# A hybrid encoder layer on eight cores: half of a parked tensor returned block by block, rotations cut in four, and the next job's rows four places behind the output

## The chip, the cores and the metric

The program runs on the 8 cores of one Trainium2 chip. Each core works alone on its own share of the tokens; no core waits for another. The metric is the device time of the slowest core, in microseconds. The profiled execution is read on its slowest core, core 0.

## The reference

One encoder layer is applied to eight sequences of 4096 tokens and one of 16384, with 1024 channels, in float32. Cut to what matters:

```python
def encoder_layer(x, ...):
    z = rms_norm(x, norm_pre) @ w_in            # 1024 -> 3584
    q, k, v, g_attn, c_a, c_b, g_conv = split(z)
    q, k = rope_partial(q), rope_partial(k)     # 16 of 64 channels of a head are rotated
    # three centred windows: 128 keys by 1, 128 keys by 4, 128 keys by 16; one softmax over them
    attn = dilated_mixture_attention(q, k, v) * silu(g_attn)
    # a * sigmoid(b), depthwise conv of width 31, LayerNorm, silu, 512x512
    conv = conformer_conv(c_a, c_b, ...) * silu(g_conv)
    y = concatenate([attn, conv]) @ w_out       # 1024 -> 1024
    return x + rms_norm(y, norm_post)
```

## The kernel before

Each core does three jobs of 2048 query tokens, with 1024 tokens of context on each side. A job passes through these stages, one after the other, and only its two ends overlap with the neighbours:

- **Input rows.** `a_step(job, n)` loads a tile of 128 rows of x, ScalarE squares it, VectorE scales it (`norm_rows`, which waits for `ld_x`), TensorE transposes it and VectorE copies it into `hT` (`evict_rows`). Job 1 has 20 such tiles and job 2 has 24. At n = 2 the rotation tables are built as well (`rope_tables`).
- **Convolution branch**, `c1` to pointwise. It ends in `catC` (2 MB, bf16), half of the input of the output projection. The same memory (`CH`) is wanted as an accumulator in the attention, so `catC` is written to device memory (`parkd`) before it and read back after it. A semaphore `ld_park` tells that it is back.
- **Attention.** Four passes `hp` (a pair of heads each) of 24 steps, numbered N = 24 hp + n. In a step TensorE computes `scores`, ScalarE takes exp, VectorE multiplies by a mask (line 1202), and TensorE computes `weighted_values`. Steps 0 to 7 of a pass use far keys and are collected in `acc` (line 1097). Steps 8 to 23 make four blocks of four steps (middle and near keys), and at each block's end VectorE adds `acc` and the bank into `fin`, of which there are three (line 1105).
- **The inverse chain.** For each block, SyncE gathers the denominators (lines 420 and 421), VectorE inverts them (line 1218), SyncE writes them to device memory (line 429) and reads them back spread over the partitions (line 437), and GpSimd multiplies gate and sums (lines 539 and 544, `normalise`) and signals `pool_cat`. The blocks share one buffer in device memory: the write of a block waits for the read of the block before it. The denominators of a block are gathered behind the inverse of an earlier block on SyncE's queue.
- **Beside it in the same steps**, keys and queries of the next pass are projected (`fill_plan`: so many half chunks of four matmuls per step), evicted by ScalarE (line 924), gathered by SyncE (line 404, `rope_gather`), rotated by VectorE (`rotate`, lines 1117 to 1125) and put back (line 413). This is done for two halves `bt` of the planes. Values are loaded from ScalarE's queue: `load_far` (line 930) at n = 12 for the next pass, `load_near` (lines 937 and 938) at n = 3.
- **Output rows.** `out_rows(job, t)` computes a tile of 128 output rows with 16 matmuls (line 662), t = 0 to 15. ScalarE squares it (line 900), VectorE scales it and adds the residual (lines 1228 to 1243), and GpSimd stores it (line 617). There are two staging buffers `ots`, so output t waits for the store of t - 2 (`st_y`). From its third to its last tile this stage is interleaved with the input rows of the next job: in place t stand `out_rows(t)` and `a_step(t)`. The next job's buffers lie where the attention keeps `fin`, so SyncE starts their loads after the last `pool_cat`.

Each engine's program is written out in order by hand; nothing reorders it. Semaphores connect the engines. GpSimd's own order is: the last `normalise`, then all 16 stores, then the weights of the next job (line 510), which wait for the last two stores; a barrier of all engines (line 505 for GpSimd) closes the stage.

## Time and profile before

| | |
|---|---|
| median of 3 runs | 2080.46 us (2076.29 to 2128.49) |
| profiled execution, its own time | 2082.74 us |
| its span on core 0, the slowest | 2081.2 us |
| spans of the other cores | 2061.2 to 2074.0 us |
| granted TensorE clock, core 0 | 0.873 |
| busy: TensorE, VectorE, ScalarE, GpSimd | 72%, 50%, 41%, 18% |

No engine is busy all the time, so the table says only that the stages have different limits. The chain that ended last and the instructions in order of time, stage by stage, tell which wait counts where. On core 0 the attention of the three jobs lies at about 350 to 582, 1026 to 1268 and 1740 to 1972 us; behind each lies the output.

### The profile page before, as it was taken

What the parts mean: (1) busy time and instruction counts of PE and PEld (TensorE: products, weight loads), DVE (VectorE), ACT (ScalarE), POOL (GpSimd) and SP (SyncE); (2) the same over time, 40 slices, a digit from 0 to 9 for tenths busy, and PEclk for the clock granted to TensorE, in tenths of its full rate; (3) what the DMA queues carried; (4) which work ended last, traced back from release to release, by engine and by line L of the source; (5) the groups of instructions that cost most, each with busy time, mean ns of one, the idle gap of its engine ahead of it and who ended that gap; (6) DMA issues with size and microseconds to landing.
All of it is one profiled execution on the core that took longest, in us unless ns stands there. A gap on an engine that the chain in (4) does not pass through costs nothing.

```text
span 2081.2 us, 31161 instructions; the slowest of 8 cores (2061.2 to 2081.2 us)
## 1 busy us (share of the span) xinstructions
PE 1491.2 (72%) x10560; PEld 746.3 (36%) x10704; DVE 1042.0 (50%) x1512; ACT 859.2 (41%) x1342; POOL 376.8 (18%) x347
## 2 busy tenths in 40 slices
PE   1687898887524758789888862465878997877456
PEld 1343333444402323333344441232433343443322
DVE  5753521675707854353066561686635303665625
ACT  4532433555404533253255541453625334554422
POOL 0000310133320000022004333000001300233321
PEclk9999999989767867899989876796999999998878
DMA  7434335254245843342624334586422243443346
GB/s 182 127 52 92 69 79 132 68 120 112 66 147 165 269 111 52 60 93 68 149 63 117 105 81 121 186 265 162 91 58 60 69 120 74 104 110 91 80 164 203
DMA packets 189563, 235.98 MB, mean 113 GB/s; under 512 B 102496, under 2 KB 153312, under 8 KB 187872
## 3 DMA queue, kind: packets, MB, share of 16 engines
q1 hardware_dynamic: 110688, 127.01, 21.1%
q0 software_dynamic: 40848, 59.98, 14.6%
q10 hardware_dynamic: 37872, 46.99, 7.7%
q8 instruction: 90, 1.47, 0.3%
q14 instruction: 65, 0.53, 0.1%
HBM read 202.17 MB, written 50.53 MB: 121 GB/s over the span
## 4 chain that ended last, share of the span: by engine, by line
PE 42%; DMA 22%; DVE 13%; issue 9%; ACT 5%; POOLq 3%; SPq 3%; POOL 2%; DVEq 0%; ACTq 0%
PE psall L644 24%; DMA s_AR<-rnorm 11%; PE psall L674 5%; PE psall L711 4%; PE psall L772 3%; POOLq L505 3%; DVE s_AR L1237 3%; DMA s_small<-s_AR 2%; DMA rnorm<-s_small 2%; PE psall L696 2%; DMA y<-s_AR 2%; PE psall L754 2%; DVE s_AR L1202 2%; DMA s_AR<-s_AR 2%; DMA s_AR<-xw 2%
## 5 line engine op out<-in xcount | busy, mean ns | idle before, releaser
L644 PE MATMUL psall<-s_hT,s_wblk 128*128 128x512 bf16 (+1 forms) x2664 | 612.2, 380 | 48.0 <-ACT s_AR L924 21.2
L1013 ACT ACTIVATE s_AR<-psall 128x1024 bf16<-128x1024 f32 x288 | 290.3, 1023 | 221.9 <-PE psall L754 217.1
L644 PEld LDWEIGHTS psall<-s_hT,s_wblk 128*128 128x128 bf16 x2752 | 256.3, 101 | 341.9 <-issue 120.5
L772 PE MATMUL psall<-s_AR 128*128 128x128 bf16 x2304 | 207.9, 238 | 133.3 <-DVE s_AR L1202 112.4
L1202 DVE TENSOR_TENSOR s_AR<-s_AR,s_cb 128x1024 bf16<-128x1024 bf16 x288 | 246.6, 875 | 93.4 <-ACT s_AR L1013 92.9
L633 PE MATMUL psall<-s_cb,s_AR 128*128 128x128 bf16 x640 | 66.6, 268 | 231.9 <-DVE s_AR L1051 214.2
L772 PEld LDWEIGHTS psall<-s_AR 128*128 128x128 bf16 x2304 | 149.9, 106 | 185.7 <-issue 172.8
L662 PE MATMUL psall<-s_wblk,s_catA 128*128 128x512 bf16 x372 | 109.1, 416 | 75.0 <-issue 36.2
L754 PE MATMUL psall<-s_AR 64*128 64x128 bf16 x2304 | 144.1, 252 | 24.1 <-DMA s_AR<-s_AR 23.8
L711 PE MATMUL psall<-s_wblk,s_hT 128*128 128x512 bf16 x618 | 152.1, 392 | 2.2 <-issue 1.6
L633 PEld LDWEIGHTS psall<-s_cb,s_AR 128*128 128x128 bf16 x640 | 51.7, 120 | 257.4 <-issue 256.0
L544 POOL TENSOR_TENSOR s_catA<-s_AR 64x512 bf16<-64x512 f32 x96 | 134.5, 1401 | 9.7
L539 POOL TENSOR_TENSOR s_AR<-s_AR,s_catA 128x512 f32<-128x512 f32 x48 | 57.1, 1190 | 401.5 <-DMA s_AR<-rnorm 401.5
L924 ACT ACTIVATE s_AR<-psall 128x512 bf16<-128x512 f32 x128 | 76.4, 597 | 122.4 <-PE psall L644 122.3
L754 PEld LDWEIGHTS psall<-s_AR 64*128 64x128 bf16 x2304 | 80.9, 105 | 108.8 <-issue 99.2
L900 ACT ACTIVATE s_AR<-psall 128x512 bf16<-128x512 f32 x96 | 57.0, 595 | 141.9 <-PE psall L662 141.8
L877 ACT ACTIVATE s_AR<-s_AR 128x1024 bf16<-128x1024 f32 x80 | 83.9, 1049 | 75.7 <-DMA s_AR<-xw 51.5
L662 PE MATMUL psall<-s_wblk,s_CH 128*128 128x512 bf16 x374 | 107.7, 411 | 0.6
L1051 DVE SCALAR_TENSOR_TENSOR s_AR<-s_AR,s_small 128x1024 bf16<-128x1024 f32 x80 | 102.7, 1284 | 10.0 <-DVE s_small L1046 2.4
L587 POOL CAST s_AR<-s_val 128x256 bf16<-128x256 f32 x80 | 69.0, 871 | 203.8 <-DMA vscr<-s_AR 203.7
L915 ACT ACTIVATE s_AR<-psall 128x512 bf16<-128x512 f32 x80 | 47.3, 595 | 129.6 <-PE psall L711 121.7
L1117 DVE LOAD_MASK_SELECT s_AR<-s_AR x24 | 0.3, 13 | 188.8 <-DMA s_AR<-s_AR 188.8
(87 smaller groups left out, 1612.5 us busy)
## 6 DMA issues: line engine op xcount, KB each, us to landing
s_AR<-xw SPq DMA_DIRECT2D x128, 512.0 KB, 6.4
y<-s_AR POOLq DMA_DIRECT2D x48, 512.0 KB, 5.8
vscr<-s_AR SPq DMA_DIRECT2D x96, 192.0 KB, 2.1
s_AR<-vscr ACTq DMA_DIRECT2D x12, 1536.0 KB, 8.0
s_AR<-rnorm SPq DMA_DIRECT2D x48, 256.0 KB
s_AR<-vscr ACTq DMA_DIRECT2D x12, 960.0 KB, 7.2
s_AR<-vscr ACTq DMA_DIRECT2D x12, 816.0 KB, 10.5
s_wblk<-wcv POOLq DMA_DIRECT2D x12, 768.0 KB, 10.6
```

The source lines that it names most:

```text
L544: ins = e.tensor_tensor(out=cat[64 * h:64 * h + 64], in0=f[64 * h:64 * h + 64], in1=r[64 * h:64 * h + 64], op=ALU.mult)
L633: ins = e.transpose(ptA[s][:, kc * 128:(kc + 1) * 128], hb[s][:, kc * 128:(kc + 1) * 128], ident_b)
L644: ins = e.matmul(ps, lhsT=wblk[slot][:, kc, c0:c0 + 128], rhs=cols(kc), start=(kc == 0), stop=(kc == 7))
L662: ins = e.matmul(PB[b4 + nh], lhsT=cat[:, t % 4, 128 * (t // 4):128 * (t // 4) + 128], rhs=wblk[nh][:, kc, :], start=(kc == 0), stop=(kc = ...
L674: ins = e.matmul(PB[s % 4], lhsT=band[s][:, k, :], rhs=u4[:, s, k:k + QL], start=(k == 0), stop=(k == 8))
L711: ins = e.matmul(PB[n % 4], lhsT=hT[:, kc, r, 128 * b:128 * b + 128], rhs=wblk[0][:, kc, :], start=(kc == 0), stop=(kc == 7), skip_group_c ...
L754: ins = e.matmul(PB[2 * (N % 2) + h][:, 128 * p:128 * p + 128], lhsT=key_cols(hp, s, p)[64 * h:64 * h + 64], rhs=query_cols(hp, s, p)[64 * ...
L772: ins = e.matmul(value_out(s, p, acc_bank(hp, g, h)), lhsT=value_rows(s, p)[:, 64 * h:64 * h + 128], rhs=P[N % 3][:, 512 * h + 128 * p:512 ...
L877: e.activation(out=hb[s], in_=xt[n % 4], func=AF.Square, accum_out=ss[s]).then_inc(sem["act_norm"], 1)
L1013: e.activation(out=P[N % 3], in_=PSALL[:, b0:b0 + 1024], func=AF.Exp, scale=0.125).then_inc(sem["act_exp"], 1)
L1051: e.scalar_tensor_tensor(out=hb[s], in0=xt[n % 4], scalar=ss[s], in1=gpre, op0=ALU.mult, op1=ALU.mult).then_inc(sem["dve_norm"], 1)
L1202: e.tensor_tensor(out=pt, in0=pt, in1=step_mask(s).unsqueeze(1).to_broadcast([128, 8, 128]), op=ALU.mult).then_inc(sem["dve_mask"], 1)
```

## The change

Five things are changed.

1. `CH` is laid out by the four query blocks, so that block b of `acc` and block b of `catC` are the same 2048 columns. The accumulator of a block is dead once its last sum is taken, and `unpark(job, b)` reads a quarter of the parked tensor (512 KB) into it, at steps 15, 19 and 23 of the last pass and behind it, on ScalarE's queue. `out_rows` waits for the quarter it needs (`ld_k0` to `ld_k3`).
2. `rotate` becomes four parts, placed at VectorE's steps 4, 5, 6 and 7 behind the end of the projections (before: all at step 5). `fill_plan` spreads the projections over 15 steps instead of 16.
3. The middle and near values have a load and a semaphore each, at n = 0 and n = 2 (before: both at n = 3); the far values are loaded at n = 10 instead of 12.
4. The weights of the post norm and the first three residual tiles are loaded at steps 11, 13 and 16 of the last pass, from ScalarE's queue, into places that are free by then (before: behind the last pass on SyncE's queue).
5. `LAG = 4`: in place t stand `out_rows(t)` and `a_step(t - 4)`.

```diff
+LAG = 4
@@ fill_plan
-        upto = min(total, -(-(n + 1) * total // 16))
+        upto = min(total, -(-(n + 1) * total // 15))
@@ layout
-        catC = CH[:, :].bitcast(BF16).rearrange("p (k r n) -> p k r n", k=4, r=4)
+        catC = CH[:, :].bitcast(BF16).rearrange("p (b k r n) -> p b k r n", b=4, k=4, r=4)
-        acc = [CH[:, 2048 * h:2048 * (h + 1)].rearrange("p (r n) -> p r n", r=4) for h in range(2)]
+        acc = CH[:, :].rearrange("p (b h r n) -> p b h r n", b=4, h=2, r=4)
@@ out_rows
-                    e.wait_ge(sem["ld_park"], m.at("ld_park", job))
                 if t % 4 == 0:
+                    e.wait_ge(sem["ld_k%d" % (t // 4)], m.at("ld_k%d" % (t // 4), job))
@@ weighted_values
                 if s == 8:
-                    e.wait_ge(sem["ld_v41"], m.at("ld_v41", (job, hp)))
+                    e.wait_ge(sem["ld_v4"], m.at("ld_v4", (job, hp)))
+                if s == 10:
+                    e.wait_ge(sem["ld_v1"], m.at("ld_v1", (job, hp)))
@@ tensor_program, the output
-                for t in range(max(NTE + 1, len(steps))):
+                for t in range(max(NTE + 1, len(steps) + LAG)):
                     if t < NTE:
                         out_rows(job, t)
-                    if t < len(steps):
-                        a_step(job + 1, t)
+                    if 0 <= t - LAG < len(steps):
+                        a_step(job + 1, t - LAG)
@@ scalar_program
+            def unpark(job, b):
+                e.wait_ge(sem["dve_acc"], m.at("dve_acc", (job, 3, 4 + b, 1)))
+                if b == 0:
+                    e.wait_ge(sem["st_park"], m.at("st_park", job))
+                e.dma_start(out=catF[:, 2048 * b:2048 * b + 2048], in_=parkd[:, 2048 * b:2048 * b + 2048]).then_inc(sem["ld_k%d" % b], 16)
+                m.put("ld_k%d" % b, job, 16)
+            def first_residuals(job, t):
+                if t == 0:
+                    e.wait_ge(sem["pe_score"], m.at("pe_score", (job, 3 * NSTEP - 1)))
+                    e.dma_start(out=gpb, in_=gpostd[:, :]).then_inc(sem["ld_gpost"], 16)
+                    ...
+                    e.wait_ge(sem["pe_pv"], m.at("pe_pv", (job, 3, 7, 1)))
+                e.dma_start(out=xt2s[t], in_=x_rows(job, t, Q0)).then_inc(sem["ld_f%d" % t], 16)
-                    if hp < 3 and n == 12:
+                    if hp < 3 and n == 10:
                         load_far(job, hp + 1)
-                    if hp > 0 and n == 3:
+                    if hp > 0 and n == 0:
+                        load_mid(job, hp)
+                    if hp > 0 and n == 2:
                         load_near(job, hp)
-                e.dma_start(out=catF, in_=parkd[:, :]).then_inc(sem["ld_park"], 16)
+                    if hp == 3 and n in (11, 13, 16):
+                        first_residuals(job, (11, 13, 16).index(n))
+                    if hp == 3 and n in (15, 19, 23):
+                        unpark(job, (n - 15) // 4)
+                unpark(job, 3)
@@ vector_program
-                        at = N - ends[bt] - 5
-                        if at >= 0 and at % NSTEP == 0 and at // NSTEP < 3:
-                            rotate(job, at // NSTEP + 1, bt)
+                        for part in range(4):
+                            at = N - ends[bt] - 4 - part
+                            if at >= 0 and at % NSTEP == 0 and at // NSTEP < 3:
+                                rotate(job, at // NSTEP + 1, bt, part)
```

TensorE at the end of the attention of job 0, before. The rows of line 662 with `s_catA` then `s_CH` are the two halves of an output tile's matmuls, and line 633 is the transposition of an input tile. Two output tiles stand ahead of the first transposition.

```order
L772 MATMUL psall<-s_AR 128x4x32 [waits dve_mask]
...
L662 MATMUL psall<-s_wblk,s_catA 128x512 [waits ld_park,act_exp,dve_acc,pool_cat,ld_w0]
L662 MATMUL psall<-s_wblk,s_catA 128x512 x3
L662 MATMUL psall<-s_wblk,s_CH 128x512 x4
L662 MATMUL psall<-s_wblk,s_catA 128x512 [waits ld_w1]
...
L662 MATMUL psall<-s_wblk,s_catA 128x512 x4
L662 MATMUL psall<-s_wblk,s_CH 128x512 x4
L633 MATMUL psall<-s_cb,s_AR 128x128 [waits dve_norm]
```

The same place after the change (line 663 is line 662 of before). Only the rows with a wait of each tile, and the last tile whole:

```order
L663 MATMUL psall<-s_wblk,s_catA 128x512 [waits act_exp,dve_acc,ld_k0,pool_cat,ld_w0]
...
L663 MATMUL psall<-s_wblk,s_catA 128x512 [waits dve_out]
...
L663 MATMUL psall<-s_wblk,s_catA 128x512 [waits dve_out,ld_k1,pool_cat]
...
L663 MATMUL psall<-s_wblk,s_catA 128x512 [waits dve_out]
L663 MATMUL psall<-s_wblk,s_catA 128x512 x3
L663 MATMUL psall<-s_wblk,s_CH 128x512 x4
...
L633 MATMUL psall<-s_cb,s_AR 128x128 [waits dve_norm]
```

Six output tiles now stand ahead of the first transposition, and the first of them waits for a quarter of the parked tensor.

VectorE behind the last pass of job 0, after the change. Line 1255 inverts the last denominators, lines 1265 to 1281 are the output tiles 0 to 3.

```order
L1255 RECIPROCAL s_small<-s_small 128x8 [waits den_in1,rn_out]
L1265 TENSOR_TENSOR s_small<-s_small 128x1 [waits ld_gpost,act_sq]
...
L1281 TENSOR_TENSOR s_AR<-s_AR 128x1024 [waits dve_out,ld_f0]
...
L1274 SCALAR_TENSOR_TENSOR s_AR<-psall,s_small,s_AR 128x512 [waits dve_out,st_y0]
...
L1274 SCALAR_TENSOR_TENSOR s_AR<-psall,s_small,s_AR 128x512 [waits dve_out,st_y1]
...
L1281 TENSOR_TENSOR s_AR<-s_AR 128x1024 [waits dve_out,ld_r3]
```

Before, the first row behind the inversion was the scaling of the next job's first input tile (line 1046, `ld_gpost,act_norm`). Now four output tiles come first, the third of which waits for the store of the first.

VectorE at steps 17 to 21 of a pass before, the rotation of the second half (line 1202 is the mask):

```order
L1202 TENSOR_TENSOR s_AR<-s_AR,s_cb 128x1024 [waits act_exp] x3
L1117 STREAM_SHUFFLE s_AR<-s_AR 128x768 [waits rp_in,dve_rot]
L1120 TENSOR_TENSOR s_AR<-s_AR,s_tabS 128x768 [waits dve_rot]
L1122 TENSOR_TENSOR s_AR<-s_AR,s_tabC 128x768
L1125 TENSOR_TENSOR s_AR<-s_AR 128x768 [waits dve_rot]
L1202 TENSOR_TENSOR s_AR<-s_AR,s_cb 128x1024 [waits act_exp]
```

And after (line 1238 is the mask):

```order
L1147 STREAM_SHUFFLE s_AR<-s_AR 128x768 [waits rp_in,dve_rot]
L1238 TENSOR_TENSOR s_AR<-s_AR,s_cb 128x1024 [waits act_exp]
L1151 TENSOR_TENSOR s_AR<-s_AR,s_tabS 128x768 [waits dve_rot]
L1238 TENSOR_TENSOR s_AR<-s_AR,s_cb 128x1024 [waits act_exp]
L1154 TENSOR_TENSOR s_AR<-s_AR,s_tabC 128x768
L1238 TENSOR_TENSOR s_AR<-s_AR,s_cb 128x1024 [waits act_exp]
L1158 TENSOR_TENSOR s_AR<-s_AR 128x768 [waits dve_rot]
```

The first part has moved two masks ahead, and a mask stands between any two parts.

## Rows read from the trace of the kernel before

**Rows 1.** Page: the chain that ended last, its shares of the span by engine.
```profile
PE 42%; DMA 22%; DVE 13%; issue 9%; ACT 5%; POOLq 3%; SPq 3%; POOL 2%; DVEq 0%; ACTq 0%
```

**Rows 2.** Core 0 in order of time, job 0's output: start us, duration us, engine.
```profile
581.67 0.34 ACTq L1026 DMA_DIRECT2D s_CH<-park  x1
594.10 1.49 PE L662 MATMUL psall<-s_wblk,s_catA 128*128 128x512 bf16 x3 [18.99 <-issue]
...
626.12 0.16 DVE L1046 RECIPROCAL s_small<-s_small 128x1 f32<-128x1 f32 x1 [29.57 <-ACT s_small L880]
627.89 1.01 PE L633 MATMUL psall<-s_cb,s_AR 128*128 128x128 bf16 x8 [25.01 <-DVE s_AR L1051]
```

**Rows 3.** Chain of waits, last reads of jobs 0 and 2: start us, us, what.
```profile
577.91 15.47 DMA s_AR<-rnorm
595.15 7.26 DMA s_AR<-rnorm
603.97 9.06 DMA s_AR<-rnorm
...
1968.68 13.98 DMA s_AR<-rnorm
```

**Rows 4.** In order of time: GpSimd's last sums of jobs 0 and 2.
```profile
614.47 2.57 POOL L544 TENSOR_TENSOR s_catA<-s_AR 64x512 bf16<-64x512 f32 x2
2004.76 2.58 POOL L544 TENSOR_TENSOR s_catA<-s_AR 64x512 bf16<-64x512 f32 x2
```

**Rows 5.** In order of time: stores of outputs 2 and 15, rows and stage ends.
```profile
661.35 0.53 POOL L617 DMA_DIRECT2D y<-s_AR  x1 [22.06 <-DVE s_AR L1243]
737.23 0.53 POOL L617 DMA_DIRECT2D y<-s_AR  x1 [5.23 <-DVE s_AR L1243]
754.66 3.62 PE L644 MATMUL psall<-s_hT,s_wblk 128*128 128x512 bf16 x8 [8.64 <-POOLq L505]
1416.67 0.53 POOL L617 DMA_DIRECT2D y<-s_AR  x1 [5.58 <-DVE s_AR L1243]
1417.49 0.68 DVE L1057 COPY s_hT<-psall 128x1024 bf16<-128x1024 bf16 x1
1419.55 0.68 DVE L1057 COPY s_hT<-psall 128x1024 bf16<-128x1024 bf16 x1
1437.70 0.69 DVE L1057 COPY s_hT<-psall 128x1024 bf16<-128x1024 bf16 x1 [0.77 <-PE psall L633]
1439.77 2.76 PE L644 MATMUL psall<-s_hT,s_wblk 128*128 128x512 bf16 x6 [2.18 <-POOLq L505]
```

**Rows 6.** In order of time: the output of job 2, which has no next job.
```profile
2010.14 0.63 POOL L617 DMA_DIRECT2D y<-s_AR  x1 [2.80 <-DVE s_small L1228]
2016.07 1.41 DVE L1237 SCALAR_TENSOR_TENSOR s_AR<-psall,s_small,s_AR 128x512 f32<-128x512 f32 x2 [1.57 <-DMA y<-s_AR]
2019.44 0.53 POOL L617 DMA_DIRECT2D y<-s_AR  x1 [5.12 <-DVE s_small L1228]
```

**Rows 7.** In order of time: rotations of the second half, and TensorE's wait behind three.
```profile
403.26 0.01 DVE L1117 LOAD_MASK_SELECT s_AR<-s_AR  x1 [1.81 <-DMA s_AR<-s_AR]
404.35 0.96 DVE L1120 TENSOR_TENSOR s_AR<-s_AR,s_tabS 128x768 f32<-128x768 bf16 x1
407.69 1.08 PE L772 MATMUL psall<-s_AR 128*128 128x128 bf16 x8 [4.73 <-DVE s_AR L1202]
462.15 1.07 PE L772 MATMUL psall<-s_AR 128*128 128x128 bf16 x8 [1.72 <-DVE s_AR L1202]
1917.15 1.08 PE L772 MATMUL psall<-s_AR 128*128 128x128 bf16 x8 [7.59 <-DVE s_AR L1202]
```

**Rows 8.** Chain of waits: a gather of denominators while the far values are loaded.
```profile
447.38 6.60 DMA s_small<-s_AR
```

**Rows 9.** Lines 1097 and 1105 by themselves: duration ns min/median/max.
```profile
L1097 DVE COPY s_CH<-psall x96: 675/682/693, 366.9 to 1945.2; 128x512 f32<-128x512 f32 x96
L1105 DVE TENSOR_TENSOR s_AR<-s_CH,psall x96: 673/679/689, 391.2 to 1971.1; 128x512 f32<-128x512 f32 x96
```

More of the change, by code:

```diff
@@ L486, in sync_program @@
                 e.wait_ge(sem["pe_pv"], m.at("pe_pv", (job, 3, NSTEP - 1, 1)))
-                e.dma_start(out=gpb, in_=gpostd[:, :]).then_inc(sem["ld_gpost"], 16)
-                m.put("ld_gpost", job, 16)
-                for t in range(4):
-                    load_residual(job, t)
+                load_residual(job, 3)
                 if job + 1 < NJOB:
@@ L1033, in scalar_program @@
                         out_root(job, t - 1)
[L1034 to L1035 removed]
+                    if 0 <= t - LAG < len(steps):
+                        a_step(job + 1, t - LAG)
         def vector_program(e):
@@ new lines, in rotate @@
+                if part == 0:
+                    e.wait_ge(sem["rp_in"], m.at("rp_in", (job, hp, bt)))
+                    if (hp, bt) != (0, 0):
+                        e.wait_ge(sem["dve_rot"], m.at("dve_rot", ("rot", job, hp - 1 if bt == 0 else hp, 1 - bt)))
+                    e.stream_shuffle(out=ropeB, in_=a, mask=[8 * (i // 8 ^ 1) + i % 8 for i in range(32)]).then_inc(sem["dve_rot"], 1)
+                    m.put("dve_rot", ("swap", job, hp, bt))
+                if part == 1:
+                    e.wait_ge(sem["dve_rot"], m.at("dve_rot", ("swap", job, hp, bt)))
+                    e.tensor_tensor(out=ropeT, in0=ropeB, in1=tabS[:, c0:c0 + 768], op=ALU.mult).then_inc(sem["dve_rot"], 1)
+                    m.put("dve_rot", ("sin", job, hp, bt))
@@ L1221, in vector_program @@
                 steps = a_steps(job + 1) if job + 1 < NJOB else []
-                for t in range(max(NTE + 1, len(steps))):
+                for t in range(max(NTE + 1, len(steps) + LAG)):
                     if 1 <= t <= NTE:
```

103 lines of the change are left out of this document (53 added, 50 removed).

## The prediction

> **What bounds the kernel now.** I read the page's chain first. It runs through every engine and gives 22% to DMA and 42% to TensorE [rows 1], so waits of small transfers count here and no engine's sum does. Then I read core 0 in order of time where two stages meet. Behind the attention of job 0 ScalarE issues the whole parked tensor at 581.67. TensorE has then been idle since 575.1 and starts the output at 594.10, having waited 18.99 us. It does two tiles and stands again for 25.01 us, until the next job's first row is scaled at 626.12 [rows 2]. That row's load starts behind the last sum of the inverse chain, which ends at 614.47 + 2.57 = 617.0 [rows 4]. So the point that starts everything is this one, called C; the wait for the parked tensor delays it only because it runs beside the chain. The chain's read takes 15.47 us in job 0 and 13.98 in job 2 while the parked tensor comes, and 7.26 without it [rows 3].
>
> From 626 on, outputs and input rows share the places. Thirteen stores lie between 661.35 and 737.23, which makes 5.84 us a place, and VectorE hardly rests in them. Behind the last store come 17.4 us until the next stage's first matmul (754.66), and 23.1 us in job 1 (1416.67 to 1439.77) [rows 5].
>
> **The lag.** C starts the input rows. Outputs 0 to 3 no longer stand in places that also hold an input row; they come while the rows are waited for. Four places of 5.8 us leave the mixed stretch: 23.2 us a transition, of which there are two, so 46.4. Nothing of them is added behind, since the same 16 outputs have to end before GpSimd loads the next weights.
>
> Part of it comes back, as input rows are left over behind the last output. Eight such places took 20.2 us (1417.49 to 1437.70); undisturbed, one takes 2.06 (1417.49 to 1419.55), so 16.5 are rows and 3.7 a collision with the weights [rows 5]. Before, four were left in job 0 and eight in job 1; now it is eight and twelve. Job 0's tail becomes what job 1's was, 23.1 instead of 17.4: 5.7 lost. Job 1's becomes 12 places of 2.06 + 3.7 + 2.9 around them = 31.3 instead of 23.1: 8.2 lost. Together 13.9.
>
> **The start of the rows.** One wait is new. Output 2 needs the store of output 0, and GpSimd can't issue that before C, as its last sums stand ahead of the stores. A store takes 5.9 us until VectorE goes on (2010.14 to 2016.07), and an output takes VectorE 3.4 (2016.07 to 2019.44) [rows 6]. Outputs 2 and 3 stand ahead of the first input row on VectorE. With 2 us more for the store, which meets five loads here, the row is scaled at C + 8 + 6.8 = C + 14.8, against C + 9.1 before (626.1 minus 617.0): 5.7 later. Queued behind it on VectorE and ScalarE is everything, so this counts in full, twice.
>
> C itself moves. From the read at 577.91 on, undisturbed, it would be three reads of 7.3, two steps of 1.6 between them and 4.0 of sums, which is 607.0, or 10.0 earlier than 617.0 [rows 3, 4]. Not all of that is to be had. Three quarters, 1.5 MB, still come beside the last two or three reads; 2 MB cost 15.47 - 7.26 = 8.2, so they cost between 0 and 8.2, and I take 5.2, since only the fourth quarter meets a read as squarely as before. The last pass also slows by 1.5 us: seven more DMA issues on ScalarE at 0.34 each [rows 2] are 2.4, and I take 1.5 of it as not hidden. So C is 3.3 us earlier, and the rows start 5.7 - 3.3 = 2.4 later. Two transitions: 4.8 lost.
>
> The Trainium skill (DMA: Bandwidth & Descriptors, Queues, rings and completion order) says that each DMA engine takes turns between the queues it has work for, whole packets at a time. The rows agree: the parked tensor on ScalarE's queue doubled a read on SyncE's [rows 3], while 2.5 MB behind the last read on its own queue made it 9.06. By that rule the new loads on ScalarE's queue cost as much as the old one; the second rival has that case.
>
> **Job 2 has no next job.** Its output starts early, too, but from output 2 on it hangs on the stores. The third store was at C + 12.1 (2019.44 minus 2007.3) and will be at C + 5.9 + 3.4 + 0.1 = C + 9.4 [rows 4, 6]. That is 2.7, and 3.3 for C: 6.0 won. The 18.99 us of TensorE and the load of the post norm are hidden, but they only uncover this.
>
> **Inside the attention.** A rotation of the second half stops VectorE for its wait (1.81 in the row) and its four operations, 403.26 to about 406.8, before a mask can go. TensorE stood 4.73 us there, 1.72 in the mildest and 7.59 in the worst of the nine such places, about 41 us together [rows 7]. An operation takes up to 0.96 [rows 7]. In four parts, only the first and its wait stop the masks in one piece. But that part has moved two steps ahead and its data one, so its wait grows by a step. A step is 2.4 us in the mean (232 us of attention over 96) and shorter behind the projections; my estimate there is 1.5. The other parts, some 2.5 us, come between masks, and I take a sixth of them to be paid. Per place 4.6 - 2.5 + 1.5 + 0.1 = 3.7 is left of 4.6: 0.9 won, 8 for nine. Bounds are 10 lost (waits grow, nothing else) and 25 won (only waits remain).
>
> Projections in 15 steps instead of 16 move a sixth of a chunk from steps where TensorE is full into the first steps of a pass, where it stands for the inverse chain. Eight matmuls of 512 columns took 3.62 at half the clock [rows 5], so the four of a half chunk take 0.9 at the full one; nine of them moved and a third of that absorbed makes 3 (0 to 8). The far values loaded at n = 10 are out of the way of the first denominators of a pass, whose gather took 6.60 us beside them [rows 8]. That is on the chain in one pass and has slack in most: 6 for nine passes (0 to 20). The middle and near values were never waited for and only change which link of the chain they meet: 0. The extra issues on ScalarE cost 1.5 a pass, three passes: 4.5 lost. Sum: 8 + 3 + 6 - 4.5 = 12.5 won.
>
> The new layout costs nothing: line 1105 reads `acc` in runs of 128 and takes 679 ns, line 1097 writes 512 in one run and takes 682 [rows 9].
>
> **Sum.** 46.4 - 13.9 - 4.8 + 6.0 + 12.5 = 46.2 us less. The profiled execution took 2082.74, 2.3 above the median of 2080.46, so it gives 2036.5 and the median gives 2034.3. I predict 2034, 2.2% less. A measurement of this kernel can tell about 2% from no change, which is 2038.9.
>
> **Rivals.**
> *Nothing but the places.* C does not move (the quarters and residuals cost the chain what the parked tensor did) and the attention gains nothing, as the gathers are waited for instead. Then 46.4 - 13.9 - 2 x 5.7 + 2.7 = 23.8: 2057. For it: every load that is taken from behind the pass is put beside the chain. Against: the chain had 10 us of disturbance, and 8.2 of that in one block.
> *The chain chokes, and it is slower.* 4 MB on ScalarE's queue within the last 13 steps hold up each of the reads of blocks 12 and 13 by 8.2 and the one before them, so that the sums of blocks 14 and 15, which wait for a free `fin`, stop VectorE and TensorE for 8 us a pass. C comes 12.7 later than before. Rows: 2 x (12.7 + 5.7) = 36.8 lost; job 2: 10.0 lost; attention 12.5 - 24 = 11.5 lost; 46.4 - 13.9 - 36.8 - 10.0 - 11.5 = -25.8: 2106. It decides from the point where C is about 8 us later than before. Against: a quarter is 512 KB and has several steps to land. That the skill's rule shares queues evenly speaks for it.
> *All of it.* C 9.8 earlier, each rotation down to its wait and the far values out of every pass's way, 30 in the attention: 46.4 - 13.9 + 8.2 + 12.5 + 30 = 83: 1997.
> That the change doesn't do what it says is out: the order shows six tiles ahead of the first transposition and a mask between any two parts.
>
> **How the numbers follow.** My forecast, 2018 to 2050, has 0.50; only the places, 2050 to 2070, 0.30; all of it, 1990 to 2018, 0.14; the choked chain, 2070 and above, 0.06. A range of 2002 to 2066 leaves out about 2 in 10. Seven tenths of my own case lie below 2038.9. Faster by over 2%: 0.35 + 0.14 = 0.49; slower by over 2% (above 2122), 0.04; the rest, 0.47.
>
> **What would show it.** The start of the output on TensorE 10 us nearer to the last pass; six tiles, then a wait of some 20 us, with VectorE's third output held by a store; the first row scaled some 15 us behind C; some 23 and 31 us between the last store and the next stage; places still at 5.8; the reads of blocks 12 to 15 between 7 and 11 us. TensorE's waits behind second-half rotations would sum to some 33 instead of 41. The prediction is wrong if places get longer, if C does not lie before 617 relative to the same start of the last pass, or if the leftover rows take more than 2.5 us each.

## The result, and the profile after

The changed kernel takes 2064.34 us (median of 20 runs, 2060.21 to 2146.26) against 2076.83 (20 runs of the kernel before beside them): ratio 0.9943, 95% interval 0.9928 to 0.9958. That is 12 us less where 46 were forecast. Runs in which the cores of one die had a lower granted clock are left out of the ratio, but not of the two medians.

The cores run the same work, but their waits fall differently, so I add up parts of a job as the mean of all eight cores of one profiled execution. An attention is counted from the start of its first exponential to the start of its last, and what lies behind from there to the first matmul of the next stage.

| us, mean of 8 cores | before | after | won | forecast |
|---|---|---|---|---|
| attention, passes 0 to 2, three jobs | 513.0 | 513.2 | -0.2 | 17 |
| attention, last pass, three jobs | 134.4 | 148.9 | -14.5 | -4.5 |
| last exponential to next stage, jobs 0, 1 | 180.4, 186.0 | 168.3, 178.5 | 19.6 | 27.7 |
| last exponential to the end, job 2 | 116.1 | 106.9 | 9.2 | 6.0 |
| everything else (convolutions) | 939.1 | 935.5 | 3.6 | 0 |
| whole execution | 2069.0 | 2051.3 | 17.7 | 46.2 |

The cores also spread more, 2039.8 to 2072.0 where it was 2061.2 to 2081.2, and the metric is the slowest: of the mean's 17.7 us, the slowest core shows 9.2. Core 0 was the slowest and is now the fastest; core 1 is the slowest. The rows of core 0 below serve for the mechanism, the means of eight cores for the sizes.

**Behind the attention.** In the page's chain (now that of core 1) the share of DMA is 25%, where [rows 1] has 22%:

```profile
PE 39%; DMA 25%; DVE 13%; issue 8%; SPq 4%; ACT 4%; POOL 2%; POOLq 2%; DVEq 0%; ACTq 0%
```

Core 0 of the changed kernel in order of time, job 0's output (answers to [rows 2, 4]; the last exponential ends at 577.46):

```profile
586.03 1.29 DVE L1134 TENSOR_TENSOR s_AR<-s_CH,psall 128x512 f32<-128x512 f32 x2 [7.77 <-POOL s_catA L544]
587.78 1.87 PE L663 MATMUL psall<-s_wblk,s_catA 128*128 128x512 bf16 x4 [8.77 <-DVE s_AR L1134]
...
612.97 2.57 POOL L544 TENSOR_TENSOR s_catA<-s_AR 64x512 bf16<-64x512 f32 x2
...
616.25 1.17 POOL L617 DMA_DIRECT2D y<-s_AR  x2 [0.39 <-issue]
...
624.26 1.41 DVE L1274 SCALAR_TENSOR_TENSOR s_AR<-psall,s_small,s_AR 128x512 f32<-128x512 f32 x2 [14.60 <-DMA y<-s_AR]
...
630.69 0.15 DVE L1074 RECIPROCAL s_small<-s_small 128x1 f32<-128x1 f32 x1
...
639.70 0.53 POOL L617 DMA_DIRECT2D y<-s_AR  x1 [7.84 <-DVE s_AR L1281]
...
645.46 0.53 POOL L617 DMA_DIRECT2D y<-s_AR  x1 [5.23 <-DVE s_AR L1281]
668.11 0.53 POOL L617 DMA_DIRECT2D y<-s_AR  x1 [22.12 <-DVE s_AR L1281]
```

TensorE waits 8.77 us for its output where it waited 18.99, and now for VectorE's last sum. C is 612.97 + 2.57 = 615.5. VectorE's third output is held 14.60 us by the store of the first, as forecast, and the first row is scaled from 630.69 on, C + 15.2 (C + 9.1 before, from the same reciprocal). The store of output 4 (639.70) comes 8.4 us behind the one ahead of it; then a place takes 5.76, but for the one of 22.65 in which the rotation tables are built, which was there before as well (638.74 to 661.35, the end of it in [rows 5]). The job ends so, beside [rows 5]:

```profile
714.42 0.53 POOL L617 DMA_DIRECT2D y<-s_AR  x1 [5.23 <-DVE s_AR L1281]
720.18 0.53 POOL L617 DMA_DIRECT2D y<-s_AR  x1 [5.24 <-DVE s_AR L1281]
742.15 18.17 PE L644 MATMUL psall<-s_hT,s_wblk 128*128 128x512 bf16 x72 [2.33 <-POOLq L505]
```

The chain of waits of core 0, reads of the inverses of blocks 12 to 15 (start us, us), beside [rows 3]: all between 7 and 11 us, but none at 7.3.

```profile
572.99 8.93 DMA s_AR<-rnorm
583.69 7.82 DMA s_AR<-rnorm
593.26 8.60 DMA s_AR<-rnorm
603.42 8.12 DMA s_AR<-rnorm
```

**The new layout** costs nothing, as in [rows 9] (one line by itself, ns min/median/max):

```profile
L1125 DVE COPY s_CH<-psall x96: 673/681/693, 364.5 to 1909.7; 128x512 f32<-128x512 f32 x96
L1134 DVE TENSOR_TENSOR s_AR<-s_CH,psall x96: 673/681/689, 388.3 to 1940.7; 128x512 f32<-128x512 f32 x96
```

**Inside a pass** the waits moved. (Step n here and below is the interval from the exponential of step n to the next one, summed over the passes named.) Step 7 of the six passes 1 and 2 takes 6.7 us less (23.1 to 16.4), but step 8 takes 11.8 more (17.1 to 28.9). Core 0, last pass of job 0, shows what stands there:

```profile
548.28 5.76 DVE L1238 TENSOR_TENSOR s_AR<-s_AR,s_cb 128x1024 bf16<-128x1024 bf16 x2
...
549.52 3.98 POOL L530 COPY s_AR<-s_AR 128x2176 bf16<-128x2176 bf16 x1 [0.31 <-POOL s_catA L544]
549.90 1.01 PE L775 MATMUL psall<-s_AR 128*128 128x128 bf16 x8 [5.67 <-DVE s_AR L1238]
...
554.30 1.08 PE L775 MATMUL psall<-s_AR 128*128 128x128 bf16 x8 [2.85 <-DVE s_AR L1238]
```

The denominators land and one mask runs, then GpSimd copies the near keys (549.52 to 553.50), and VectorE's second mask, otherwise 0.69 us, ends only at 554.04: two masks take 5.76. This agrees with the Trainium skill (SBUF — State Buffer, SBUF: two separate sides): a VectorE operation with two SBUF inputs and a GpSimd operation that reads SBUF exclude each other for a whole instruction. An earlier end of the wait at step 7 only brings the masks in front of the copy; e6_near, below, moves the copy away.

### The profile page after: what moved, and what is told of

Same layout as the page of the kernel before. It is cut to its first block, busy times and chain, and to the rows that moved or that the text cites. A ratio compares the mean times of both kernels' runs of the same rounds, so it can differ in the third digit from the quotient of the medians.

```text
span 2072.0 us, 31359 instructions; the slowest of 8 cores (2039.8 to 2072.0 us)
## 1 busy us (share of the span) xinstructions
PE 1512.4 (73%) x10704; PEld 755.6 (36%) x10704; DVE 1062.1 (51%) x1512; ACT 862.7 (42%) x1342; POOL 379.2 (18%) x347
## 4 chain that ended last, share of the span: by engine, by line
PE 39%; DMA 25%; DVE 13%; issue 8%; SPq 4%; ACT 4%; POOL 2%; POOLq 2%; DVEq 0%; ACTq 0%
PE psall L644 22%; DMA s_AR<-rnorm 12%; PE psall L675 5%; PE psall L712 3%; DMA y<-s_AR 3%; DMA s_AR<-s_AR 3%; PE psall L775 3%; DMA rnorm<-s_small 3%; DMA s_small<-s_AR 2%; DVE s_AR L1274 2%; POOLq L505 2%; PE psall L697 2%; DVE s_AR L1238 2%; POOL s_AR L587 2%; SPq L414 2%
## 5 line engine op out<-in xcount | busy, mean ns | idle before, releaser
L775 PE MATMUL psall<-s_AR 128*128 128x128 bf16 x2304 | 214.8, 244 | 156.4 <-DVE s_AR L1238 125.0
L1238 DVE TENSOR_TENSOR s_AR<-s_AR,s_cb 128x1024 bf16<-128x1024 bf16 x288 | 262.6, 931 | 82.8 <-ACT s_AR L1038 82.2
L775 PEld LDWEIGHTS psall<-s_AR 128*128 128x128 bf16 x2304 | 155.7, 108 | 211.4 <-issue 202.0
L663 PE MATMUL psall<-s_wblk,s_catA 128*128 128x512 bf16 x384 | 111.0, 416 | 93.3 <-DVE s_AR L1274 61.5
L755 PE MATMUL psall<-s_AR 64*128 64x128 bf16 x2304 | 148.5, 258 | 24.0 <-DMA s_AR<-s_AR 23.9
L1134 DVE TENSOR_TENSOR s_AR<-s_CH,psall 128x512 f32<-128x512 f32 x96 | 61.6, 682 | 82.0 <-POOL s_catA L544 68.4
L1274 DVE SCALAR_TENSOR_TENSOR s_AR<-psall,s_small,s_AR 128x512 f32<-128x512 f32 x96 | 67.7, 746 | 67.7 <-DMA y<-s_AR 62.3
```

The source lines that it names most:

```text
L663: ins = e.matmul(PB[b4 + nh], lhsT=cat, rhs=wblk[nh][:, kc, :], start=(kc == 0), stop=(kc == 7))
L755: ins = e.matmul(PB[2 * (N % 2) + h][:, 128 * p:128 * p + 128], lhsT=key_cols(hp, s, p)[64 * h:64 * h + 64], rhs=query_cols(hp, s, p)[64 * ...
L775: ins = e.matmul(value_out(s, p, acc_bank(hp, g, h)), lhsT=value_rows(s, p)[:, 64 * h:64 * h + 128], rhs=P[N % 3][:, 512 * h + 128 * p:512 ...
L1238: e.tensor_tensor(out=pt, in0=pt, in1=step_mask(s).unsqueeze(1).to_broadcast([128, 8, 128]), op=ALU.mult).then_inc(sem["dve_mask"], 1)
L1274: ins = e.scalar_tensor_tensor(out=ots[s][:, nh * 512:(nh + 1) * 512], in0=PB[2 * (tt % 3) + nh], scalar=a0, in1=gpb[:, nh * 512:(nh + 1) ...
```

## The experiments

Ratios are to the kernel before, on the same chip and in the same set; sums are of the three jobs, mean of 8 cores. Kernels whose passes 0 to 2 are alike differ by up to 5 us there (510.2 to 515.4 in six), and C and the last pass by 1 to 2 us a job.

| run | ratio, 95% interval | passes 0-2 | last pass | behind it |
|---|---|---|---|---|
| before | | 513.0 | 134.4 | 482.5 |
| changed | 0.9943 [0.9928, 0.9958] | 513.2 | 148.9 | 453.7 |
| e1_lag0 | 1.0006 [0.9971, 1.0041] | 514.7 | 151.4 | 466.9 |
| e2_loads | 0.9933 [0.9910, 0.9956] | 522.5 | 147.6 | 453.6 |
| e3_rot1 | 0.9906 [0.9871, 0.9941] | 504.6 | 148.3 | 458.0 |
| e4_last | 1.0012 [0.9989, 1.0035] | 514.3 | 144.9 | 480.4 |
| e5_output | 0.9949 [0.9931, 0.9968] | 511.7 | 153.4 | 452.4 |
| e6_near | 0.9991 [0.9974, 1.0007] | 525.2 | 149.3 | 448.7 |
| e7_both | 0.9935 [0.9911, 0.9958] | 513.8 | 153.5 | 448.3 |
| e8_nearrot | 0.9939 [0.9918, 0.9960] | 511.5 | 152.1 | 445.6 |
| e9_resid | 0.9962 [0.9944, 0.9980] | 512.6 | 135.5 | 472.6 |
| e10_park | 0.9949 [0.9929, 0.9970] | 515.4 | 146.8 | 462.5 |
| e11_slack | 0.9918 [0.9889, 0.9948] | 513.6 | 149.5 | 451.7 |
| e12_early | 0.9929 [0.9887, 0.9970] | 512.3 | 150.3 | 448.3 |
| e13_rotearly | 0.9933 [0.9896, 0.9970] | 502.2 | 154.4 | 453.4 |
| e14_all | 0.9944 [0.9906, 0.9983] | 510.2 | 146.0 | 452.3 |
| e15_values | 0.9932 [0.9913, 0.9951] | 510.2 | 152.5 | 451.6 |
| e16_slack | 0.9928 [0.9915, 0.9941] | 511.0 | 147.4 | 451.5 |

**The lag alone.**
```diff
-LAG = 4
+LAG = 0
...
```


> The changed kernel with LAG = 0: output tile t and input tile t of the next job share a place again; all else as changed. If the lag is worth what the stage between two jobs shows (places of the mixed stretch 90 us instead of 110, the leftover rows 23 and 32 us instead of 17 and 23, the first row scaled 15.5 us instead of 9 behind the end of the inverse chain), undoing it costs 20 - 6 - 6 = 8 us in the first transition and 20 - 9 - 6 = 5 in the second: about 2077, a ratio of 1.000 to the kernel before. If the lag were worth the 23 us a transition that I took for its core, the ratio would be 1.012 or more; if it is worth nothing, 0.994 like the changed kernel.

The ratio is 1.0006, so the lag is worth about 13 us, as expected from the stages. Behind the last exponential 13.2 us are lost in all; the first row stands at C + 9.1 again, the rows take 111.1 us again where they took 90.7.

**The values' loads.**
```diff
-                    if hp < 3 and n == 10:
+                    if hp < 3 and n == 12:
                         load_far(job, hp + 1)
-                    if hp > 0 and n == 0:
+                    if hp > 0 and n == 3:
                         load_mid(job, hp)
-                    if hp > 0 and n == 2:
                         load_near(job, hp)
```


> The changed kernel with the middle and near values loaded together at n = 3 and the far values at n = 12, as before; both signals are kept. Theory A: at n = 0 and n = 2 these loads meet the read back of the inverses of blocks 0 and 1, and VectorE's last sum of the pass waits longer for a free fin (the step from n = 2 to 3 of the last pass took 6.8, 9.5 and 5.6 us instead of 6.0, 6.8 and 4.0). Then undoing it shortens the first seven steps of passes 1 to 3 by about 2 us each, some 15 to 20 us in all, while the far loads give back up to 5: ratio 0.985 to 0.989. Rival B, that their place only decides which link of the chain they meet: 0.994, unchanged.

The total is the same within the interval, so rival B holds. Passes 0 to 2 are 8 us longer than in the changed kernel and the two that share its passes, e1_lag0 and e4_last (514.1 in the mean of the three): over nine passes steps 7 and 8 take 5 us less, steps 19 and 20 take 18 more.

**The rotation in one piece.** SyncE's scatter of the rotated rows goes back with it, from eight steps behind the projections to seven.
```diff
-                        at = N - ends[bt] - 8
+                        at = N - ends[bt] - 7
...
-                            at = N - ends[bt] - 4 - part
+                            at = N - ends[bt] - 5
```


> The changed kernel with each rotation in one piece at VectorE's step 5 behind the projections and its scatter at step 7, as before; projections still in 15 steps. The step times of both traces give 2 us in all for the four pieces in the second halves of the passes, so undoing them should cost 2 us: ratio 0.995. My prediction's term was 8 us, which would be 0.998. If the pieces cost something (first part waits for the gather while masks stand behind it), the ratio is below 0.993.

Passes 0 to 2 take 504.6 against 514.1: there one piece is worth 10 us over four. The ratio is 0.9906, lower and not higher, but its interval reaches into that of the changed kernel.

**All eight early loads behind the last exponential.** The three residual rows with the gain table and the four park blocks stand behind the loop of steps.

> The changed kernel with its eight loads of the last pass (post norm, residual tiles 0 to 2, four quarters of the parked tensor) issued in a row behind the last exp of the pass instead of at steps 11 to 23. Theory C: these loads slow the last pass, which grew from 45 to 49.5 us a job; then the last pass is back at 45 or 46, 4 us a job shorter, and the end of the inverse chain moves back by up to 8 us as the loads all meet its reads: sum 0 to +12 us, ratio 0.994 to 1.000. Rival A (the early value loads slow it): the last pass keeps 48 or more, and the ratio is 0.996 to 1.002.

C comes 6 to 8 us later a job and what lies behind takes 26.7 us more, while the last passes lose only 4.0. That seemed to clear the loads, since the last pass kept 10 of its 14.5. The next set shows that it did not.

**All attention edits undone.** Rotation, projections and loads as before; what is left is the output's order and the early loads.
```diff
-        upto = min(total, -(-(n + 1) * total // 15))
+        upto = min(total, -(-(n + 1) * total // 16))
...
```


> The changed kernel with every edit to the attention passes undone except those that the new order behind them needs: the second half is rotated in one piece at its step 5 with its scatter at step 7, the projections are spread in sixteenths, the next far values are loaded at step 12, and the middle and near values both at step 3. What is left of the change: the parked half by blocks, the first residual rows and their issues by ScalarE in the last pass, four places of lag. Theory A (the edits to the loads and the rotation are what lengthened the passes; what lies behind the last exponential is worth what the traces show, 12 + 8 + 9 = 29 us over the three jobs): attention about 213, 212 and 222 us as before the change, ratio 0.986 (some 2053 us). Theory B (the last pass is lengthened by the eight issues and transfers put into it, or the wait just moves from place to place in every pass): attention 217 to 219 us, ratio 0.991 to 0.993.

Theory A falls on the last pass: passes 0 to 2 are as before (511.7), the last passes take 153.4, 19 more than before. Most of it stands at one place, step 19: 7.8, 7.2 and 8.2 us, where the kernel before has 1.6, 2.7 and 1.6. Core 0 in order of time, with that place:

```profile
552.88 0.52 SPq L438 DMA_DIRECT2D s_AR<-rnorm  x1
...
553.72 0.51 SPq L421 DMA_DIRECT2D s_small<-s_AR  x1
...
554.18 0.33 ACTq L953 DMA_DIRECT2D s_CH<-park  x1
...
555.50 0.43 ACTq L962 DMA_DIRECT2D s_AR<-xw  x1
...
558.99 0.33 ACTq L953 DMA_DIRECT2D s_CH<-park  x1
566.06 1.15 POOL L539 TENSOR_TENSOR s_AR<-s_AR,s_catA 128x512 f32<-128x512 f32 x1 [12.49 <-DMA s_AR<-rnorm]
566.44 0.20 DVE L1254 RECIPROCAL s_small<-s_small 128x8 f32<-128x8 f32 x1 [7.94 <-DMA s_small<-s_AR]
...
567.91 1.01 PE L775 MATMUL psall<-s_AR 128*128 128x128 bf16 x8 [9.15 <-DVE s_AR L1237]
...
569.62 1.02 ACT L1038 ACTIVATE s_AR<-psall 128x1024 bf16<-128x1024 f32 x1 [9.68 <-PE psall L755]
```

SyncE issues the 256 KB read of block 11's inverses (552.88), then the 2 KB gather of block 12's denominators (553.72). ScalarE's 512 KB loads come at 554.18, 555.50 and 558.99, behind three that it issued from 548.46 to 550.99. The read lets GpSimd go on at 566.06, 13.2 us after its issue, and the gather behind it lets VectorE go on 0.4 us later. VectorE's reciprocal has waited 7.94 us with masks queued behind it, TensorE 9.15 and ScalarE 9.68. The Trainium skill (DMA: Bandwidth & Descriptors, Issuing engines are not separate DMA queues) says that transfers run on the same 16 DMA engines whoever issues them; the rows agree, at 13.2 us for a read that took 7.26 alone [rows 3].

**The near keys' copy at step 1 of passes 1 to 3.**
```diff
-                    if hp < 4 and n == 4:
+                    if hp < 4 and n == (4 if hp == 0 else 1):
                         near_keys(job, hp)
```


> The changed kernel with one thing moved: GpSimd's copy of the near keys stands at step 1 of passes 1 to 3 in place of step 4, so it comes ahead of the multiplication of block 1 by its inverses and not behind it. Theory (the reads of the inverses now land some 4 us sooner in passes 1 to 3, but GpSimd's copy, 3.9 us, then holds VectorE's masks at steps 7 and 8, so that nothing is gained): with the copy gone from there steps 7 and 8 of passes 1 to 3 lose about 3 us together in each, 9 places, some 20 to 27 us in all, ratio to the changed kernel 0.988, to the one before 0.982 to 0.985. Rival (the chain of small transfers for the inverses binds those steps, the copy only lies beside it; or the copy at step 1 holds VectorE's masks there just as long): 0 to 6 us, ratio to the one before 0.991 to 0.995.

The copy's price was real: steps 7 and 8 of the six passes 1 and 2 fell from 45.3 to 26.4 us. But step 12 rose from 16.5 to 38.1, and step 3 took 9 more: slower than the changed kernel. Step 12 is another meeting, and two cores of this one run in the same pass of job 1 tell how it comes about. First core 0:

```profile
1107.32 2.47 SPq L405 DMA_DIRECT2D s_AR<-s_AR  x4
...
1108.48 0.37 ACTq L933 DMA_DIRECT2D s_AR<-vscr  x1
...
1117.83 0.01 DVE L1147 LOAD_MASK_SELECT s_AR<-s_AR  x1 [9.22 <-DMA s_AR<-s_AR]
```

And core 6:

```profile
1105.67 2.47 SPq L405 DMA_DIRECT2D s_AR<-s_AR  x4
...
1108.79 0.37 ACTq L933 DMA_DIRECT2D s_AR<-vscr  x1
1109.69 0.01 DVE L1147 LOAD_MASK_SELECT s_AR<-s_AR  x1 [1.04 <-DMA s_AR<-s_AR]
```

The far values (1.5 MB) are issued 1.2 us after the gather of the rows to rotate began, or 3.1 us after. In the first case VectorE's shuffle waits 9.22 us, in the second 1.04. All cores and jobs show the same. Passes 1 and 2 make 48 such places in this run. In 22 of them the far values come up to 2.0 us after the first gather, and the shuffle waits 6.8 to 10.2 us; in the 26 where they come later, it waits at most 4.8. In the changed kernel 2 places of 48 are of the first kind. With the far values at step 12 (before, e5_output) there is none, and no wait is over 0.3 us.

What puts a core on one side or the other is open. In the pass above, the two cores without the long wait had lost time earlier (core 6 took 5.8 us at step 7, core 1 took 6.6 at step 3). But in the next pass of that job core 5 took 6.5 us at step 3 and still waited, and core 2 took 5.1 and did not.

**Both together.** The copy at step 1, in the kernel with the attention edits undone.

> The edits of the two kernels ahead of it together: attention loads, projections and rotation as before the change, and the near keys copied at step 1 of passes 1 to 3. Theory A with the copy's theory: 0.986 less 20 us, about 0.977. If the copy is worth something only where the inverses land early (the new loads), this equals the first of this set within 0.3%.

No gain in the passes: over passes 0 to 2 of the three jobs step 7 takes 9.6 us less than in the six kernels with all attention edits undone, and step 3 takes 8.8 more. **With the rotation in one piece** it is the same story:

> The changed kernel with the rotation of the second half in one piece (which alone gave 0.9906) and the near keys copied at step 1 of passes 1 to 3. If the two act apart from each other: 0.9906 less what the copy alone gives (theory 20 us: 0.981; rival 0 to 6 us: 0.988 to 0.991).

Step 13 takes 38.4 us where e3_rot1 and e13_rotearly have 23.7.

**Which of the early loads.** From e5_output, first the residual rows and the table (2 MB) behind the last exponential, then the park blocks (1.5 MB) instead.

> The kernel with the attention edits undone, whose last pass took 52.7, 51.7 and 49.1 us (46 to 42 before the change) with all of the surplus at one place, the 7 to 8 us between the exponentials of steps 19 and 20. Here its gain table and first three residual rows (2 MB) are loaded after the last exponential; the three park blocks stay at steps 15, 19 and 23. Theory (the 2 KB gathers of the denominators wait on SyncE's queue behind the 256 KB read of the inverses, which shares the DMA engines with 3.5 MB of the last pass's loads; VectorE's reciprocal waits for the gather with the masks queued behind it): with 2 of 3.5 MB gone the interval falls to 2 to 4 us, the last pass to 46 to 48 us, and part of it is paid back as a later end of the inverse chain (4 to 5 us of the 9 that all eight loads behind the pass cost). Rival (the interval is a price of the new order itself, of the reciprocal's place, whatever is loaded): the interval stays at 7 to 8 us.

> The same kernel with the other half moved: the four park blocks are read after the last exponential, the gain table and the three residual rows stay in the last pass. Theory as for the run ahead: 1.5 of 3.5 MB gone, and the block read at step 15 is the one issued within 1 us of the gather, so the interval after step 19 falls as much or more (to 2 to 4 us); the first output matmul stands some 15 us behind the last exponential in place of 9, the inverse chain ends 4 to 5 us later. Rival: 7 to 8 us as before.

Most of it is the 2 MB. Without them the interval after step 19 is 2.4, 2.5 and 2.2 us and the last passes take 135.5, as before the change. Without the park blocks it is still 7.0, 6.0 and 5.1, and the last passes are 6.6 us shorter. And the 17.9 us come back behind: 472.6 against 452.4, and more than the 6.6 of the park blocks does (462.5). Core 0 of e9_resid shows both, the reciprocal without a wait at 567.00, and block 12's multiplication, which now waits for its read beside the same rows (574.66):

```profile
567.00 0.19 DVE L1254 RECIPROCAL s_small<-s_small 128x8 f32<-128x8 f32 x1
...
569.00 0.54 SPq L438 DMA_DIRECT2D s_AR<-rnorm  x1
...
574.66 2.22 ACTq L962 DMA_DIRECT2D s_AR<-xw  x3
...
579.44 1.15 POOL L539 TENSOR_TENSOR s_AR<-s_AR,s_catA 128x512 f32<-128x512 f32 x1 [10.57 <-DMA s_AR<-rnorm]
```

**The reciprocal two steps later.**
```diff
-                        at = N - merge_step(b) - 4
+                        at = N - merge_step(b) - (6 if b == 0 and N > 3 * NSTEP else 4)
```


> The same kernel, all loads in place, with VectorE's reciprocal of the last pass's block 0 two steps later (step 19 in place of 17 in its own count) and the write of these inverses as well. Theory (in-order VectorE waits at the reciprocal with two masks behind it, TensorE and ScalarE behind those): the wait stands later by the two steps, some 3 us, so the interval shrinks by about 3 us at most, and the gather, which lands 12 us after its issue, still ends it: the last pass 1 to 3 us shorter, the inverse chain later by up to 3 us, nothing gained in all. Rival (the gather is late by only a few us, and the place of the reciprocal makes the wait): the wait is gone, the last pass 6 us shorter, ratio to the one before 0.985.

The theory holds: the wait stands at step 21 now (6.3, 6.1 and 5.2 us; step 19 is 1.4, 1.1 and 1.4), the last passes get 3.9 us shorter in all, and what lies behind is not longer. The timed ratio is the second lowest, with an interval that reaches into that of e5_output.

**Other steps for the same loads**: the table at step 3, the rows at steps 10 to 12.

> The kernel with the attention edits undone and all loads in the last pass, but these at other steps: the gain table alone at step 3, the three residual rows at steps 10, 11 and 12 in place of 11, 13 and 16; the park blocks stay at 15, 19 and 23. Theory (the interval after step 19, 7 to 8 us, comes from the megabytes that share the DMA engines with the read of the inverses and the gather behind it at steps 14 to 19): with 2 MB done or nearly done before the gather is issued, the interval falls to about 3 us as when those loads stood behind the last exponential (2.2 to 2.5 us), but the end of the inverse chain stays at 38 us behind the last exponential and not 44 to 45: about 5 us a job less than with all loads at the old steps, ratio to the one before about 0.988. Rival (a transfer costs its 5 to 6 us wherever it stands beside the chain of small ones): the table lengthens the wait of step 2 or 7 and the rows the interval after step 19: nothing is gained, 0.993 to 0.995.

Nearer the rival: the interval after step 19 is 7.1, 5.5 and 5.5, the last passes 3 us shorter in all. Step 3 became 7.2 to 7.7 us, and for a reason that I had not foreseen: ScalarE's issue of the table, third behind the middle and near values, itself takes 6.40 us (core 0, job 0), with the exponentials behind it. It takes 4.67 to 8.51 us in all 24 places of the eight cores. In e13_rotearly, where the values are issued at steps 0 and 2, it takes 0.35 to 0.51 in 19 of 24.

```profile
536.99 0.37 ACTq L939 DMA_DIRECT2D s_AR<-vscr  x1
537.44 0.49 ACTq L945 DMA_DIRECT2D s_AR<-vscr  x1
538.02 6.40 ACTq L1049 DMA_DIRECT2D s_AR<-gpost  x1
```

In the kernel with the rotation in one piece, and with the later reciprocal added, these steps gain nothing either:

> The same new steps for the table and the residual rows, in the kernel that gave the lowest time so far (the changed one with the second half rotated in one piece, 0.9906; its interval after step 19 was 3.4 us on one core looked at). Theory: the last passes of that kernel are less disturbed by the loads, so 0 to 3 us a job are won: 0.986 to 0.990. Rival: no gain or a loss at steps 2 and 7, 0.990 to 0.994.

> The first of this set with the reciprocal of the last pass's block 0 two steps later as well. If the gather now lands within 3 us of its old place, the wait is gone altogether: last pass 45 to 46 us, ratio about 0.985; if the wait is a whole transfer's, it stands two steps later and the ratio equals the first's.

e13_rotearly confirms the rotation (passes 0 to 2 at 502.2). e14_all has the shortest last passes with all loads in them, 146.0, between its two cases: a wait of 3.9, 3.7 and 2.5 us is left at step 21. Its ratio can't be told from the others.

**The best edits together.** The rotation in one piece, the values at step 3, the far values at step 10; then the later reciprocal with it.

> The changed kernel with the second half rotated in one piece and the middle and near values both loaded at step 3 again; the far values stay at step 10, the projections in fifteenths. Of the kernels so far passes 0 to 2 took 514 us in the change, 503 with the rotation in one piece, 522.5 with the loads at their old steps and the rotation in four, 512.6 with everything old. In the one with the old loads steps 7 and 8 took 53 us over nine places and 58 in the changed one, while steps 19 and 20 took 18 us more. Theory (these two differences belong to two edits: the values at steps 0 and 2 cost about 5 us, the far values at step 10 win more than that): passes 0 to 2 take 498 us, ratio 0.988. Rival (the two belong together, as the chain that is held at step 3 is late at step 20 as well): 503 to 512 us, ratio 0.990 to 0.994.

> The same with the reciprocal of the last pass's block 0 two steps later. In the kernels with all attention edits undone that took 1.3 us a job off the last pass (149.5 against 153.4 in three) and nothing off what lies behind. Theory: the same here, 4 us: 0.986. Rival: this kernel has no wait at step 19 of the last pass, so nothing changes: equal to the one ahead within 0.2%.

The rival holds for the first. Steps 7 and 8 take 47.7 us in these two kernels over nine passes where the one-piece kernels have 58.0, as hoped. Step 13 takes 43.1 where they have 23.7, and step 21 58.9 against 52.5. The chain that was early at step 8 meets the far values at step 13: in e15_values they come up to 2.0 us after the first gather in 24 places of 48, and the shuffle waits 3.6 to 7.0 us in all of these but one; in the other 24 it waits at most 0.4. For the second, the last passes are 5 us shorter and the ratio is equal. The premise of its rival was false, as e15_values does wait at step 19 of the last pass (8.2, 7.4 and 8.3 us). No combination is told apart from e3_rot1, the lowest measured; that it beats the change is likely by its passes (10 us in two kernels) and not shown by its time.

## Why the prediction was wrong

Two steps failed, both inside the attention: the term for the loads in the last pass, which priced their issue and put their transfer at nothing, and the term for the rotation, which left out who waits for its last part.

**The output and the rows: the mechanism was right, its sum 28.8 against 33.7 forecast.** The first row stands at C + 15.8 and 15.6 (forecast 14.8; before 9.1 and 9.2), the tails behind the last store are 22.9 and 32.2 us (forecast 23.1 and 31.3). C came 4.4, 2.4 and 3.9 us earlier relative to the last exponential. My 10.0 - 5.2 = 4.8 was for that; the 3.3 has the last pass's 1.5 taken off, which the attention's 4.5 took off once more, so the sum counted it twice. Job 2's third store stands at C + 7.3 (forecast 9.4), and job 2 won 9.2 instead of 6.0. Mis-sized was the lag: from the first scaled row to the last store it was 111.0 and 111.1 us and is 90.7 and 90.1, so 20.3 and 21.0 are won where I had 23.2. Output 4's place takes 8.4 us and not 5.8 (core 0), being the first that waits for a store with a row beside it. The rest is the row's start, 6.5 us later against C where I had 5.7.

**The attention: here it failed, 12.5 won forecast, 14.7 lost measured.** Three terms make this up; by their own kernels they come to 16.0 lost, which is within the spread of such sums.

*"Bounds are 10 lost and 25 won", and I took 8 won for the rotation in four parts.* It is 10.7 lost, just beyond the bound: passes 0 to 2 take 503.4 in the two kernels with one piece and 514.1 in the three with four. (The 8 was a slip besides: a sixth of 2.5 is 0.4 and not the 0.1 that I added, which leaves 5.) I priced what the parts take from masks and left out who waits for the last part. Core 0, job 0, rotation in four parts, with SyncE's scatter of the rotated rows behind it:

```profile
399.01 0.96 DVE L1147 STREAM_SHUFFLE s_AR<-s_AR 128x768 bf16<-128x768 bf16 x1
...
404.22 0.95 DVE L1158 TENSOR_TENSOR s_AR<-s_AR 128x768 bf16<-128x768 bf16 x1
...
405.24 3.83 SPq L414 DMA_DIRECT2D s_AR<-s_AR  x4
```

In one piece, the same place of e3_rot1:

```profile
399.95 0.95 DVE L1147 STREAM_SHUFFLE s_AR<-s_AR 128x768 bf16<-128x768 bf16 x1
...
402.54 0.96 DVE L1158 TENSOR_TENSOR s_AR<-s_AR 128x768 bf16<-128x768 bf16 x1
...
403.57 2.47 SPq L414 DMA_DIRECT2D s_AR<-s_AR  x4
```

From shuffle to scatter it is 6.2 us in parts and 3.6 in one piece, and in both the scatter follows within 0.1 us of the last operation, so its new place in SyncE's order does not hold it. In the mean of all cores and of passes 0 to 2 it is 6.3 against 3.7 for the second half and 9.2 against 3.6 for the first, and the second half's scatter starts 54.6 us after the pass's first exponential, against 50.7. SyncE's queue, which also carries the denominators, stands behind it. Steps 19 to 23 of passes 0 to 2, where the second half is rotated, went from 111.0 us to 109.1 and not down by 8. By steps the 10.7 us are 3.9 at steps 19 to 23, 5.1 at steps 0 to 8 of the passes, where the inverse chain is waited for, and 1.7 between. That the late scatter causes all of it is argued from these rows, not shown. A second cause is open: at steps 19 to 23 the granted clock is 0.681 in the changed kernel and 0.739 in e3_rot1, and the same matmuls keep TensorE busy for 64.3 us in the nine passes and for 58.7.

*Projections, far values and values in two loads: 9 forecast, 9.2 measured* (503.4 with the new ones, 512.6 with the old, both with the rotation in one piece). But the parts were not mine. With the middle and near values back at step 3 and all else new (e15_values, e16_slack) it is 510.6, so the projections and the far values won 2.0 where I had 9, which is within the spread, and the values in two loads won 7.2 where I had 0. "The middle and near values were never waited for and only change which link of the chain they meet: 0" hides a loss of some 10 at steps 7 and 8 that later steps give back. Such terms don't add: each of e6_near, e7_both, e8_nearrot and e15_values took 10 to 19 us off steps 7 and 8 and had 9 to 31 put on at steps 3, 12 or 13.

*"The extra issues on ScalarE cost 1.5 a pass": 14.5 measured in three last passes.* I priced the issue (0.34 us each) and not the transfer. I had the transfers as a rival, "the chain chokes", with 8 us a pass and only together with a late C; it came at 5 us a last pass and with C early. Two causes stand in for each other here. With the values at steps 0 and 2, steps 8 to 15 of the three last passes take 45.2 us (35.0 before the change, and 35.6 in e6_near, where the near keys' copy is gone from there), and the early loads then cost only 4.0 (e4_last). With the values at step 3, steps 8 to 15 are 35.2, but steps 16 to 23 take 46.7 (e2_loads) where they took 29.9. Only without both is the pass as short as before (e9_resid). Each cause alone holds most of the loss, so taking one away proved little: e4_last misled me until e5_output. The granted clock goes with the waits: 0.78 in the last passes before, 0.70 in the changed kernel and 0.76 in e9_resid, with TensorE busy 82.9, 88.1 and 84.4 us, so some 5 of the 14.5 us are slower matmuls at most.

So the total was near the rival "nothing but the places" (2057) with the parts swapped: C did move, and the attention lost more than that.

## What to carry to other kernels

A load moved into a stretch where an in-order engine waits for small transfers costs what it delays them, not what its issue costs: 2 MB cost some 6 us a job in the last pass and some 7 behind it, so the place changed the row it stood in and hardly the sum. Where waits are meetings of queues, price an edit by the whole loop, since a wait that ends early leads to the next meeting. And an operation cut into parts is late by the work between them for whoever waits for the last.

## What the runs showed of the hardware

- An issue can itself stand: ScalarE's third load in 1.03 us took 6.40 us to issue, where the two ahead of it take 0.37 and 0.49 (e12_early, core 0).
- With 1.5 MB issued up to 2.0 us after a small gather, that gather's reader waited 6.8 to 10.2 us in 22 places of 22; issued later, at most 4.8 us in 26 places (e6_near).
- Beside a GpSimd copy of 3.98 us two masks of 0.69 us took 5.76 (the changed kernel, core 0).
